# Cache keys in four parts from GpSimd's queue, pair 0's scores ahead of the last query slot, last down chunks by bank

## The diff under test

Five things move; the computation is the same.
- Start: g_mix and the first two key weight chunks are issued from ScalarE's queue, the second x chunk is split in thirds, the bias constants are loaded behind the last x chunk and their product comes behind the last k, and GpSimd starts the 20 small constants after the seventh x chunk instead of the second.
- Cache keys: four loads of 448 KB from GpSimd's queue, behind slots hq 0, mo 0, hg 0 and hg 1, instead of one of 1,792 KB from SyncE's queue behind ak 1,2. Key rows and cache values are issued from GpSimd's queue too.
- Attention: scores of pair 0 come ahead of the last query slot, and the mask additions of pairs 0 and 1 ahead of the sample's operands.
- MLP: the sum of squares comes ahead of the second up product; the last four down chunks run bank by bank.
- End: scaling by g_final is spread over the banks, and ScalarE's queue stores two of the four parts of y. Some gate steps are also put behind later slots.

```diff
@@ -578,18 +578,18 @@
             dve.tensor_tensor(LOW[SLOT[m][0]][SLOT[m][1]], chunk(m), ring_high[q % 2].bitcast(F32), ALU.subtract).then_inc(on("ring_low"), 1)
 
 
+        def load_mk(eng, k):
+            eng.dma_start(mk_raw[:, k, :], i_["wv3"][:, k * 256:(k + 1) * 256]).then_inc(loaded("mk", k)[0], 16)
+
         def start_sync(sp):
-            sp.dma_start(gmix, i_["g_mix"]).then_inc(loaded("gain", 0)[0], 16)
-            for k in range(KD):
-                sp.dma_start(mk_raw[:, k, :], i_["wv3"][:, k * 256:(k + 1) * 256]).then_inc(loaded("mk", k)[0], 16)
-                if k:
-                    sp.dma_start(x_raw[:, k, :], i_["x"][k]).then_inc(loaded("x", k)[0], 16)
-                else:
-                    for g, (t0, t1) in enumerate(THIRDS):
-                        sp.dma_start(x_raw[:, 0, t0:t1], i_["x"][0, :, t0:t1]).then_inc(loaded("x0", g)[0], 16)
-                if k == 5:
-                    for dst, src in ((ident, i_["c_ident"]), (toe_in, i_["c_bias_dist"]), (raug[0:32, :], i_["rel_bias"])):
-                        sp.dma_start(dst, src).then_inc(on("bias_rows_in0"), 16)
+            for g, (t0, t1) in enumerate(THIRDS):
+                sp.dma_start(x_raw[:, 0, t0:t1], i_["x"][0, :, t0:t1]).then_inc(loaded("x0", g)[0], 16)
+            for k in range(1, KD):
+                if k > 1:
+                    load_mk(sp, k)
+                sp.dma_start(x_raw[:, k, :], i_["x"][k]).then_inc(loaded("x", k)[0], 16)
+            for dst, src in ((ident, i_["c_ident"]), (toe_in, i_["c_bias_dist"]), (raug[0:32, :], i_["rel_bias"])):
+                sp.dma_start(dst, src).then_inc(on("bias_rows_in0"), 16)
             sp.dma_start(wv_raw[0], i_["wv0"]).then_inc(loaded("wv", 0)[0], 16)
             sp.dma_start(wv_raw[1], i_["wv1"]).then_inc(loaded("wv", 1)[0], 16)
             sp.dma_start(wv_raw[2], i_["wv2"]).then_inc(loaded("wv", 2)[0], 16)
@@ -597,40 +597,44 @@
             load(sp, M_HF)
             load(sp, M_HF + 1)
 
+        CONV_CONSTS, CONSTS_BEHIND = 3, 6
+
         def start_pool(pool):
-            pool.wait_ge(*loaded("x", 1))
-            for dst, src in ((convw, i_["mlstm_conv_w"]), (gout, i_["g_heads"]), (gffn, i_["g_ffn"]), (gfin, i_["g_final"]),
-                             (lb[:, 0, :], i_["hgrn_lb_raw"]), (sel, i_["c_sel"]), (gateb, i_["mlstm_gate_b"]), (m0[:, 1:2], i_["state_m"]),
-                             (Ss, i_["state_S"]), (Zq[:, :, 131:134], i_["state_conv"][:, 0:2, :]),
-                             (Z[0][:, 131:134], i_["state_conv"][:, 2, :]), (Z[1][:, 131:134], i_["state_conv"][:, 3, :])) + tuple(
+            pool.wait_ge(*loaded("x", CONSTS_BEHIND))
+            for n, (dst, src) in enumerate(((convw, i_["mlstm_conv_w"]), (Z[0][:, 131:134], i_["state_conv"][:, 2, :]),
+                             (Z[1][:, 131:134], i_["state_conv"][:, 3, :]), (gateb, i_["mlstm_gate_b"]), (m0[:, 1:2], i_["state_m"]),
+                             (lb[:, 0, :], i_["hgrn_lb_raw"]), (Zq[:, :, 131:134], i_["state_conv"][:, 0:2, :]), (sel, i_["c_sel"]),
+                             (gout, i_["g_heads"]), (gffn, i_["g_ffn"]), (gfin, i_["g_final"]), (Ss, i_["state_S"])) + tuple(
                                  (CC[pt, 1, a, (0, 1)[h2]:(64, 65)[h2]], i_["state_C"][pt, a]) for a, h2, pt in PAIRS) + tuple(
-                                 (CC[pt, 1, a, (64, 0)[h2]:(65, 1)[h2]], i_["state_n"][pt, a]) for a, h2, pt in PAIRS):
-                pool.dma_start(dst, src, allow_slow_non_contiguous=True).then_inc(on("consts_in"), 16)
-
-        NCONST = 16 * 20
+                                 (CC[pt, 1, a, (64, 0)[h2]:(65, 1)[h2]], i_["state_n"][pt, a]) for a, h2, pt in PAIRS)):
+                pool.dma_start(dst, src, allow_slow_non_contiguous=True).then_inc(on("conv_consts_in" if n < CONV_CONSTS else "consts_in"), 16)
+
+        NCONST = 16 * (20 - CONV_CONSTS)
+
+        def highs_of(k):
+
+            return 0 if k == 0 else 3 if k == 1 else 7 + 2 * (k - 2)
 
         def start_act(act):
+            act.dma_start(gmix, i_["g_mix"]).then_inc(loaded("gain", 0)[0], 16)
+            load_mk(act, 0)
+            load_mk(act, 1)
             act.wait_ge(on("ones_made"), 1)
             act.activation(spare, eps, ACT.Sqrt)
             act.wait_ge(*loaded("gain", 0))
             for k in range(KD):
-                if k == 0:
-                    act.wait_ge(*loaded("mk", 0))
-                    act.activation(mk_high[:, 0, :], mk_raw[:, 0, :], ACT.Copy).then_inc(on("mk_high"), 1)
+                act.wait_ge(*loaded(*(("x", k) if k else ("mk", 0))))
+                act.activation(mk_high[:, k, :], mk_raw[:, k, :], ACT.Copy).then_inc(on("mk_high"), 1)
+                for g, (t0, t1) in enumerate(THIRDS if k < 2 else ((0, NX),)):
+                    if k == 0:
+                        act.wait_ge(*loaded("x0", g))
+                    act.activation(XH[:, k, t0:t1], x_raw[:, k, t0:t1], ACT.Copy, scale=gmix[:, k:k + 1]).then_inc(on("x_high"), 1)
                 if k:
-                    act.wait_ge(*loaded("x", k))
-                if k == 0:
-                    for g, (t0, t1) in enumerate(THIRDS):
-                        act.wait_ge(*loaded("x0", g))
-                        act.activation(XH[:, 0, t0:t1], x_raw[:, 0, t0:t1], ACT.Copy, scale=gmix[:, 0:1]).then_inc(on("x_high"), 1)
-                else:
-                    act.activation(mk_high[:, k, :], mk_raw[:, k, :], ACT.Copy).then_inc(on("mk_high"), 1)
-                    act.activation(XH[:, k, :], x_raw[:, k, :], ACT.Copy, scale=gmix[:, k:k + 1]).then_inc(on("x_high"), 1)
                     if k >= 4:
                         act.wait_ge(on("squares_added"), k - 3)
                     act.activation(sq[k % 3], x_raw[:, k, :], ACT.Square, scale=D ** -0.5).then_inc(on("x_high"), 1)
-            act.wait_ge(on("x_low"), KD + 2)
-            act.wait_ge(on("x_high"), 2 * KD + 1)
+            act.wait_ge(on("x_low"), KD + 4)
+            act.wait_ge(on("x_high"), highs_of(KD))
             wv_high(act, 0)
             act.wait_ge(on("squares_psum"), 1)
             act.activation(rcol[:, 0:NCOL], PS[:, 7, RCOL_AT:RCOL_AT + NCOL], ACT.Sqrt, bias=eps)
@@ -661,25 +665,24 @@
                 for _ in range(n):
                     pe.matmul(PS[:, 1, 0:P], ones, ones, start=True, stop=True)
             for k in range(KD):
-                if k:
-                    pe.wait_ge(on("x_low"), k + 3)
+                if k > 1:
+                    pe.wait_ge(on("x_low"), k + 5)
                 pe.wait_ge(on("mk_low"), k + 1)
                 for n in range(2):
                     ws = slice(n * P, (n + 1) * P)
                     for g, (t0, t1) in enumerate(THIRDS):
                         out = PS[:, mk_bank(n, g), 0:t1 - t0]
-                        if k == 0:
-                            pe.wait_ge(on("x_low"), g + 1)
+                        if k < 2 and n == 0:
+                            pe.wait_ge(on("x_low"), 3 * k + g + 1)
                         pe.matmul(out, mk_low[:, k, ws], XH[:, k, t0:t1], start=(k == 0), stop=False)
                         pe.matmul(out, mk_high[:, k, ws], XL[:, k, t0:t1], start=False, stop=False)
                         mm = pe.matmul(out, mk_high[:, k, ws], XH[:, k, t0:t1], start=False, stop=(k == KD - 1))
                         if k == KD - 1:
                             mm.then_inc(on("mk_psum"), 1)
-                if k == 6:
-                    pe.wait_ge(on("bias_rows_in0"), 48)
-                    pe.wait_ge(on("ones_made"), 3)
-                    for a in range(2):
-                        pe.matmul(bias_part(a), raug, toe_in[:, a * FW // 2:(a + 1) * FW // 2], start=True, stop=True).then_inc(on("bias_psum"), 1)
+            pe.wait_ge(on("bias_rows_in0"), 48)
+            pe.wait_ge(on("ones_made"), 3)
+            for a in range(2):
+                pe.matmul(bias_part(a), raug, toe_in[:, a * FW // 2:(a + 1) * FW // 2], start=True, stop=True).then_inc(on("bias_psum"), 1)
 
         RCOL_AT, ROW_AT = 480, 344
 
@@ -738,20 +741,17 @@
             dve.memset(raug[32:33, :], 1.0).then_inc(on("ones_made"), 1)
             dve.wait_ge(*loaded("gain", 0))
             for k in range(KD):
+                mk_low_dve(dve, k)
+                if k >= 2:
+                    dve.wait_ge(on("x_low"), k + 4)
+                for g, (t0, t1) in enumerate(THIRDS if k < 2 else ((0, NX),)):
+                    dve.wait_ge(on("x_high"), highs_of(k) + g + 1)
+                    dve.scalar_tensor_tensor(XL[:, k, t0:t1], x_raw[:, k, t0:t1], gmix[:, k:k + 1], XH.bitcast(F32)[:, k, t0:t1],
+                                             ALU.mult, ALU.subtract).then_inc(on("x_low"), 1)
                 if k == 0:
-                    mk_low_dve(dve, 0)
-                    for g, (t0, t1) in enumerate(THIRDS):
-                        dve.wait_ge(on("x_high"), g + 1)
-                        dve.scalar_tensor_tensor(XL[:, 0, t0:t1], x_raw[:, 0, t0:t1], gmix[:, 0:1], XH.bitcast(F32)[:, 0, t0:t1],
```

(113 more changed lines are left out.)

## What the kernel has to compute

```python
z = rmsnorm(x, g_mix) @ w_in
aq, ak, av, mq, mk, mv, mo, mi, mf, hq, hf, hi, hg = split(z)
attn_out = attn_fn(aq, ak, av)      # three dilated windows with a relative bias, mixed by their log sums
                                    # the sample's 4 tokens also attend to 896 kept rows of a key and value cache
qk   = silu(causal_conv([mq, mk], conv_buf, conv_w))
h_m  = mlstm_chunked(q, k, mv, mi, log_sigmoid(mf), C0, n0, m0)
h_h  = hgrn2_chunked(silu(hq), 1 - f_gate, log(f_gate), hi, S0)
mix  = [attn_out, sigmoid(mo) * norm(h_m), sigmoid(hg) * norm(h_h)]
x    = x + mix @ w_out
x    = x + square(relu(rmsnorm(x, g_ffn) @ w_up)) @ w_down
y    = rmsnorm(x, g_final)          # plus new keys, values and states
```

## Where the time went without the edit

| what | value |
|---|---|
| median of 3 runs | 432.09 us |
| the profiled execution's own time | 431.05 us |
| span of its slowest core (core 5) | 429.3 us |
| spans of cores 0 to 7 | 423.1, 427.8, 428.6, 424.3, 424.3, 429.3, 428.1, 422.9 us |
| TensorE busy | 412.4 us, 96% of the span |
| VectorE, ScalarE, GpSimd busy | 185.5, 129.8, 37.3 us |
| bytes moved by DMA | 76.58 MB, mean 178 GB/s |

### Its profile

One profiled execution on the slowest core, in us unless ns is written; L12 is line 12 of the kernel. 1 busy time (PEld: TensorE's weight loads), 2 busy tenths in 40 slices (PEclk: granted clock), 3 DMA queues, 4 the chain that ended last, 5 costly groups with the idle time before them and its releaser, 6 DMA issues.

```text
span 429.3 us, 8438 instructions; the slowest of 8 cores (422.9 to 429.3 us)
## 1 busy us (share of the span) xinstructions
PE 412.4 (96%) x3550; PEld 393.0 (92%) x3550; DVE 185.5 (43%) x479; ACT 129.8 (30%) x270; POOL 37.3 (9%) x73
## 2 busy tenths in 40 slices
PE   8889999999999999999979999899999999999994
PEld 7778999989999999999979987489999999999994
DVE  3876498864201457152447725953321111111113
ACT  4862571732211465224610213620300000000023
POOL 0900000200001013000000003400500000000000
PEclk9999999999999999999989999999999999999999
DMA  6998240005113414344633287999999999994001
GB/s 176 262 327 297 75 117 21 0 2 195 50 49 107 145 50 148 104 142 118 197 134 113 57 244 212 320 316 339 335 319 306 341 332 342 304 302 182 2 2 51
DMA packets 29786, 76.58 MB, mean 178 GB/s; under 512 B 4259, under 2 KB 12535, under 8 KB 29108
## 3 DMA queue, kind: packets, MB, share of 16 engines
q1 hardware_dynamic: 29108, 75.88, 55.6%
q0 software_dynamic: 640, 0.16, 0.3%
HBM read 73.07 MB, written 5.06 MB: 182 GB/s over the span
## 4 chain that ended last, share of the span: by engine, by line
PE 74%; DVE 10%; DMA 6%; ACT 3%; SPq 3%; issue 2%; POOL 1%; DVEq 0%; POOLq 0%; ACTq 0%
PE PS L1906 13%; PE PS L1937 13%; PE PS L486 9%; PE PS L407 8%; PE PS L409 8%; PE PS L408 8%; PE PS L1852 3%; DMA x_raw<-in_x 3%; DMA ring<-in_w 2%; DVE conv_k L776 2%; PE PS L1726 1%; SPq L584 1%; SPq L586 1%; POOL bias_pair L1655 1%; PE PS L1695 1%
## 5 line engine op out<-in xcount | busy, mean ns | idle before, releaser
L407 PE MATMUL PS<-wv_high,x_low 128*128 128x384 f32 (+1 forms) x168 | 54.8, 326 | 0.9 <-ACT values_attn L512 0.9
L409 PE MATMUL PS<-wv_high,x_high 128*128 128x384 f32 (+1 forms) x168 | 53.7, 320 | 0.0
L408 PE MATMUL PS<-wv_low,x_high 128*128 128x384 f32 (+1 forms) x168 | 53.6, 319 | 0.0
L1906 PE MATMUL PS<-x_scaled,weights 128*128 128x132 f32 x400 | 48.9, 276 | 0.0
L1921 DVE TENSOR_TENSOR hidden<-hidden_relu 128x132 f32<-128x132 f32 x32 | 9.5, 297 | 86.5 <-ACT hidden_relu L1914 86.5
L1906 PEld LDWEIGHTS PS<-x_scaled,weights 128*128 128x128 f32 x400 | 46.9, 190 | 0.0
L409 PE MATMUL PS<-x_high,ring_high 128*128 128x342 f32 (+1 forms) x144 | 46.0, 319 | 0.0
L408 PE MATMUL PS<-x_low,ring_high 128*128 128x342 f32 (+1 forms) x144 | 45.9, 319 | 0.0
L1937 PE MATMUL PS<-hidden,weights 128*128 128x132 f32 x368 | 45.2, 276 | 0.3 <-issue 0.3
L1937 PEld LDWEIGHTS PS<-hidden,weights 128*128 128x128 f32 x368 | 43.2, 190 | 0.5 <-issue 0.5
L486 PE MATMUL PS<-x_own,ring 128*128 128x132 f32 (+1 forms) x320 | 40.8, 284 | 2.1 <-DMA ring<-in_w 2.1
(11 more groups left out here) (420 smaller groups left out, 673.9 us busy)
## 6 DMA issues: line engine op xcount, KB each, us to landing
weights<-in_w SPq DMA_DIRECT2D x56, 512.0 KB, 9.6
ring<-in_w SPq DMA_DIRECT2D x30, 512.0 KB, 4.8
late_slot<-in_w SPq DMA_DIRECT2D x8, 512.0 KB, 9.4
x_raw<-in_x SPq DMA_DIRECT2D x7, 514.0 KB, 10.6
wv_raw<-in_wv SPq DMA_DIRECT2D x2, 1536.0 KB, 20.0
bias_of_pairs<-bias_by_distance SPq DMA_DIRECT2D x16, 128.0 KB
ak_slot<-in_w SPq DMA_DIRECT2D x4, 512.0 KB, 7.1
bias_pair<-bias_of_pairs SPq DMA_DIRECT2D x4, 512.0 KB, 8.7
```

Of the source, the lines that this page charges most:

```text
L407: pe.matmul(out, ll, rh, start=(n == 0), stop=False)
L408: pe.matmul(out, lh, rl_, start=False, stop=False)
L409: mm = pe.matmul(out, lh, rh, start=False, stop=(n == len(terms) - 1))
L1906: mm = pe.matmul(PS[:, 2 + f % 2, 0:OWN], w[:, k], xg2[:, k, :], start=(k == 0), stop=(k == KD - 1))
```

## Measured

Slower: a run takes 1.6% more time than it did.

| | before | after |
|---|---|---|
| time (two executions before, three after) | 432.03 to 432.09 us | 438.62 to 439.06 us |
| span of the slowest core, profiled | 429.3 us (core 5) | 437.2 us (core 0) |
| mean span of the 8 cores, profiled | 426.1 us | 434.0 us |

The change makes the kernel slower: the ratio of the times is 1.0157, with a 95% interval of 1.0128 to 1.0187.

A forecast was written before the change was run, and what follows sets the result against it. TensorE, busy 96% of the span, bounds; the last core decides. Core 5 gains about 7 us, core 6 3.7, ending last near 424.4 instead of 429.3: 4.9 off 432.1 is 427.2, with overlap and lighter load 426.8 us (422.5 to 430.5).

The forecast's parts named there:

- The step that failed in the attention stretch: Attention stretch: TensorE is idle for 2.0 of 30 us on core 6; early scores and masks recover perhaps 0.7 us.
- the strongest way to a slower kernel: Cache values behind the fourth mask addition in GpSimd's queue: about 7 us later, could cost 6 us, end at 433 us.
- The early scores: Attention stretch: early scores, together with early masks, recover perhaps 0.7 us of TensorE's idle time.
- The start: First 44 us: earlier x loads return about 1.8 us on core 6, partly eaten by the bias product; 1.3 on core 5.
- the low part of the value weights: Start: the bias product behind the last k postpones this part and eats some of the 1.8 us gain.
- The cache keys: Keys in four parts no longer hold up a weight chunk: 3.8 us on core 5, nothing on core 6.
- the ring chunk: Weight chunk delayed by the 1,792 KB load of cache keys; core 5's TensorE waits 2.1 us for the ring.
- The end: End: most of 2.07 us of squares run under the last down product; with two queues storing y, about 1.2 us.

## Review

### Why the prediction was wrong

The forecast was 426.8 us, within 422.5 to 430.5; measured were 438.6 to 439.1 us, a ratio of 1.0157 (1.0128 to 1.0187) to before. Of the 12 us between them, about 9 lie in the attention stretch, where 0.7 us were to be won and, for equal work, 8.3 were lost on the mean of the cores.

- **The main cause** is that the cache values (1,792 KB) and the key rows (964 KB) were moved out of SyncE's queue into GpSimd's, into and around a stretch in which the DMA share is 0.98 to 0.99. The stretch from the last query slot to the first up product grew from 44.1 to 50.8 us, although 1.6 us of its work had been moved ahead of it. With the values alone back in SyncE's queue it took 47.1 us, with the key rows back too 44.4 us, and the kernel then took 432.6 to 433.0 us, beside 430.8 to 433.9 us of the kernel before on the same chip. Whether the key rows alone would do as much without the values was not tried.
- **How it acts.** On core 0 the bias rows of pair 3 took 14.1 us to land. GpSimd waits for them with its mask addition, and the values were issued only behind it, at 281.5 us; TensorE then waited 4.9 us for them, and the mean granted clock was 0.76 from 292 to 306 us. On the eight cores that wait was 2.2 to 4.9 us. The order in that queue is only half of it. With the values issued ahead of the addition, still from GpSimd's queue, five of eight cores waited 9 to 10 us for the weights of pair 2 instead, because the values then shared the DMA engines with those bias rows: on one core the values took 81.7% of the engines' time for 6 us, the rows and all else of SyncE's queue 17.7%, and the addition came 21.4 us behind the issue of the rows. In SyncE's queue the values stood behind the rows, and the addition came 13.8 to 16.8 us behind their issue.
- **The step that failed in the attention stretch:** the prediction gave it a gain of 0.7 us, from TensorE's idle time before, and put the two loads on GpSimd's queue at nothing. It did name late values behind the fourth mask addition (that of pair 3), and by the right rows, but only as the strongest way to a slower kernel, outside its sum, with a price of 6 us and an end at 433 us. That case is what came: on the mean of the cores the values were issued 19.2 instead of 11.3 us behind the start of the last query slot, 7.9 us later where 7 were named, and took 13.6 instead of 10.8 us to land. The prediction took the time of the addition from the kernel before and did not ask what the key rows, moved from 12 to 3 us ahead of the last query slot, would do to it: that addition went from 15.9 to 17.5 us behind that slot's start, and with the values alone back in SyncE's queue it stood at 18.5, with the key rows back too at 16.0.
- **The early scores:** the step that early scores win back idle time of TensorE was only half right. The transposes of pairs 0 and 1 came 2.7 and 3.0 us sooner with the values and key rows back in SyncE's queue, but pair 2 waited for pair 3's bias rows, which landed no sooner than before (addition 16.0 us behind the last query slot, 15.9 before). VectorE's order puts the scores of pair 3 ahead of the scaling of pair 2. Even then the stretch took 44.4 us, against 44.1 in the kernel before, though 1.6 us of its work had been moved out of it.
- **The start:** a gain of 1.8 us on one core and 1.3 us on another was forecast; the first slot began 0.3 us later on the mean of the cores, and 0.1 to 0.6 us earlier in four further profiles with the same start. Which cores are late there changes from execution to execution, so the mean is what counts. The earlier loads of x seem to help: with the bias product back ahead of the last k it began at 37.6 us, 1.3 us earlier than in the one profile of the kernel before. But the moved product delays the low part of the value weights (a wait of 1.05 us, which the prediction saw), and lets the clock fall, which it did not see: 0.76 to 0.94 from 30 to 44 us on all cores, 1.00 with the product back. Putting it back saved 0.7 to 1.6 us ahead of the first slot and 1.7 us behind it; the kernel then took 436.0 us.
- **The cache keys:** this step held. In four parts, the wait of 2.1 us for the ring chunk on core 5 is gone, and from 205 to 228 us that core is busy for 22.57 of 23 us at full clock. From the first to the last query slot that core had taken 222.0 us, 3.4 to 3.9 more than the six cores with little or no such wait; after the change it took 220.1, where the others took 219.9 to 220.8. A core that had not waited there gained nothing, as forecast (22.58 of 23 us busy after, 22.82 before). Not forecast was that a wait of 0.9 to 1.0 us near 91 us, for the attention's values, is gone on all cores; which part of the change did that was not tried.
- **The end:** 1.2 us were forecast, 0.4 us came. The step that most of the squares run under the last down product did not come about: in TensorE's order all of them still follow that product, as one block of 1.96 us (2.07 before). And the sum of squares put ahead of the second up product now waits 0.5 us for GpSimd.

### What to carry to other kernels

In the stretch studied here, where the DMA engines are full, the order within one queue worked as a priority: the large load behind the urgent one in that queue waited its turn (13.8 to 16.8 us to the use of the urgent one), from another queue it took most of the engines (81.7%, and 21.4 us), and behind an instruction that itself waits for a transfer it added that transfer to its own (14.1 and 13.3 us in a row). Before a load is moved to another engine's queue, look at what that engine waits for just ahead of it, and at which transfers then run at the same time. And a small product that is moved to where TensorE has little else can cost its clock as well as its wait (here 1.7 us).

### What was not expected of the hardware

- 1,792 KB issued from GpSimd's queue 6.7 us behind 512 KB from SyncE's queue raised the time from issue to use of the latter to 21.4 us on one core, and to over 20 us on five of eight, against 14.2 us on core 0 of the changed kernel. From 276 to 282 us the two queues sent 105 and 131 packets, but 1.51 and 0.27 MB: the queue with the larger packets got most of the bytes.
- The granted clock fell to 0.88 over 30 to 44 us on core 5, though TensorE shows as busy for 12.95 of these 14 us. What it did before the fall was 1.62 us of products of 33 rows by 8 columns, 2.07 us with one column, and 1.05 us of waiting. On core 7 the clock went to its lower level, 1.2 GHz (0.50), at 36 us, with TensorE busy for all of the 6 us before: products that the profile shows as busy did not hold it. The Trainium skill, "TensorE: Matmul & The Clock Gate", section "What's actually happening", says that throttled is the default and that activity releases it; the trace agrees, with 0.50 on core 7 from 36 to 42 us and 1.00 again from 43 to 46 us, behind products of 264 columns.
